# Banded attention with both triangles of scores in one tile: maxima and exponentials read out of PSUM

## The edit

The scores stay in PSUM. `copy_predicated` moves the upper triangle of the previous block's scores over the same triangle of the own block, so that one tile of 128x128 holds all that a row of blocks sees. Block 0, which has no previous block, gets an addition of -1e30 to that triangle instead, and its scores have only 128 columns. The maxima and the exponentials read this tile out of PSUM; the exponentials write 512 columns a part to SBUF in place of 1024. Normalising is one operation over 512 columns in place of four scalings. There are 4 transposes a part, into bank 2 alone. DVE then multiplies the turned tile by two 0/1 triangles, to separate own and previous block for the products with the values; ACT's `probs_out` is gone. Since the exponentials read the banks of the scores, PE waits for `exp_ready` where it waited for `masked`. On ACT `exps` of h0+1 moves ahead of the second `swap`, `exps` of h0+2 ahead of the first `gate`, and `exps` of h0+3 ahead of the second `gate`. The mask table of 1024 columns becomes four triangles of 128, and the SBUF tile of constants and its load become shorter.

```diff
@@ constants: K_LATER (col > row), K_EARLIER (row > col), K_OWN (row <= col), K_NONE (-1e30 where col > row)
-K_ALL = K_MASK + 2 * T
+K_LATER, K_EARLIER, K_OWN, K_NONE = (K_MASK + P * n for n in range(4))
+K_ALL = K_MASK + 4 * P
...
+        weights = [probs[s][:, 0:T].rearrange("p (a n j) -> p a n j", a=2, n=2) for s in range(2)]
+        probs_t = view(10496, 1024).rearrange("p (b a n i) -> p b a n i", b=2, a=2, n=2)
...
@@ ACT, exps
-                    p = probs[w][:, 256 * n:256 * (n + 1)]
-                    last = act.activation(p, p, ACT.Exp, bias=neg_m[w][:, n:n + 1], scale=HD ** -0.5,
+                    p, at = probs[w][:, P * n:P * (n + 1)], 256 * (n % 2) + P
+                    last = act.activation(p, pM[:, n // 2, at:at + P], ACT.Exp, bias=neg_m[w][:, n:n + 1], scale=HD ** -0.5,
                                           accum_out=row_sum[w][:, n:n + 1])
@@ ACT, middle and tail
                     split_weights(b + 2, 0, UP_UNIT)
+                    exps(h0 + 1, 1)
                     swap(b + 1, 1, g + 1, rope0 + 3, pA[1], P // 2)
-                    probs_out(h0, 0)
-                    exps(h0 + 1, 1)
                     split_weights(b + 2, 1, UP_UNIT)
+                    exps(h0 + 2, 0)
...
                     gate(0)
-                    probs_out(h0 + 1, 1)
-                    exps(h0 + 2, 0)
                     split_weights(b + 3, 0, UP_UNIT)
+                    exps(h0 + 3, 1)
                     gate(1)
                     swa_out(2 * (RH * l + i), 2 * i)
-                    probs_out(h0 + 2, 0)
-                    exps(h0 + 3, 1)
                     split_weights(b + 3, 1, UP_UNIT)
...
@@ DVE, maxima
-                mask = K[:, K_MASK + T * half:K_MASK + T * (half + 1)]
-                dve.tensor_tensor(probs[w].rearrange("p (a t) -> p a t", a=2), pM[:, 0:2, :],
-                                  mask.unsqueeze(1).broadcast_to([P, 2, T]), ALU.add).then_inc(masked, 1)
-                dve.wait_ge(masked, no + 1)
-                st.mark(dve.reduce_max(smax[w], probs[w].rearrange("p (n k) -> p n k", n=4), AX.X))
+                blocks = pM[:, 0:2, :].rearrange("p a (n b j) -> p a n b j", n=2, b=2)
+                later = K[:, K_LATER:K_LATER + P].bitcast(I32)
+                dve.sem_inc(carrier["dve"], 1)
+                if half:
+                    st.mark(dve.copy_predicated(blocks[:, :, :, 1, :], later.unsqueeze(1).unsqueeze(1).broadcast_to([P, 2, 2, P]),
+                                                blocks[:, :, :, 0, :]))
+                else:
+                    none = K[:, K_NONE:K_NONE + P].unsqueeze(1).broadcast_to([P, 2, P])
+                    dve.tensor_tensor(blocks[:, :, 0, 1, :], blocks[:, :, 0, 1, :], none, ALU.add)
+                    st.mark(dve.copy_predicated(blocks[:, :, 1, 1, :], later.unsqueeze(1).broadcast_to([P, 2, P]), blocks[:, :, 1, 0, :]))
+                st.wait()
+                st.mark(dve.reduce_max(smax[w].rearrange("p (a n) -> p a n", a=2), blocks[:, :, :, 1, :], AX.X))
@@ DVE, normalise
-                for n in range(4):
-                    p = probs[w][:, 256 * n:256 * (n + 1)]
-                    last = dve.tensor_scalar(p, p, rden[w][:, n:n + 1], None, ALU.mult)
-                last.then_inc(p_ready, 1)
+                p = probs[w][:, 0:T].rearrange("p (n k) -> p n k", n=4)
+                dve.tensor_tensor(p, p, rden[w].unsqueeze(2).broadcast_to([P, 4, P]), ALU.mult).then_inc(p_ready, 1)
@@ DVE, probs_out
-                dve.tensor_copy(probs_t[:, T + first:2 * T], pM[:, 3, first:T]).then_inc(pt_dve, 1)
+                dve.tensor_tensor(probs_t[:, 1], turned, own.unsqueeze(1).unsqueeze(1).broadcast_to([P, 2, 2, P]), ALU.mult)
+                if half:
+                    last = dve.tensor_tensor(probs_t[:, 0], turned, earlier.unsqueeze(1).unsqueeze(1).broadcast_to([P, 2, 2, P]), ALU.mult)
+                else:
+                    last = dve.tensor_tensor(probs_t[:, 0, :, 1, :], turned[:, :, 1, :], earlier.unsqueeze(1).broadcast_to([P, 2, P]), ALU.mult)
+                last.then_inc(pt_done, 1)
@@ PE, swa_scores and swa_transposes
-                        p = slice(HD * a, HD * (a + 1))
-                        last = pe.matmul(pM[:, a, 256 * n:256 * (n + 1)], sq[p, t, P * blk:P * (blk + 1)],
-                                         k_cur[p, P * blk:P * (blk + 2)], start=True, stop=True)
+                        p, first = slice(HD * a, HD * (a + 1)), 0 if blk else P
+                        last = pe.matmul(pM[:, a, 256 * n + first:256 * (n + 1)], sq[p, t, P * blk:P * (blk + 1)],
+                                         k_cur[p, P * blk + first:P * (blk + 2)], start=True, stop=True)
...
-                for a in range(2):
-                    for n in range(0 if half else 1, 4):
-                        last = pe.transpose(pM[:, 2 + a, P * n:P * (n + 1)], probs[w][:, T * a + P * n:T * a + P * (n + 1)], ident)
+                for n in range(4):
+                    last = pe.transpose(pM[:, 2, P * n:P * (n + 1)], probs[w][:, P * n:P * (n + 1)], ident)
@@ PE, middle; likewise for h0 + 2, h0 + 3 and, ahead of the retention scores, h0 + 4
-                    pe.wait_ge(masked, h0 + 1)
+                    pe.wait_ge(exp_ready, h0 + 1)
                     swa_scores(h0 + 1, 0, 1)
```

More of the change, by code:

```diff
@@ L64 @@
 LAG, SPREAD_AT = 3, 2
-LAYER_STEPS, FIRST_PAIR_STEPS = 142, 13
+LAYER_STEPS, FIRST_PAIR_STEPS = 158, 13
 TWO_PI = 6.283185307179586
@@ L101, in constants @@
         k[:, K_DECAY + h * T:K_DECAY + (h + 1) * T] = np.where(rel >= 0, np.exp(np.maximum(rel, 0) * log_gamma), 0.0) * P ** -0.5
[L102 to L108, removed]
+    row, col = p[:, None], p[None, :]
+    k[:, K_LATER:K_LATER + P] = col > row
+    k[:, K_EARLIER:K_EARLIER + P] = row > col
+    k[:, K_OWN:K_OWN + P] = row <= col
+    k[:, K_NONE:K_NONE + P] = np.where(col > row, MASKED, 0.0)
     return k
@@ L233, in decoder @@
         key_in, head_in = sem("key_in"), sem("head_in")
-        scores, masked, max_ready, exp_ready, p_ready = sem("scores"), sem("masked"), sem("max_ready"), sem("exp_ready"), sem("p_ready")
-        pt_ps, pt_act, pt_dve, o_ps, o_hi, o_done = (sem(n) for n in ("pt_ps", "pt_act", "pt_dve", "o_ps", "o_hi", "o_done"))
+        scores, max_ready, exp_ready, p_ready = sem("scores"), sem("max_ready"), sem("exp_ready"), sem("p_ready")
+        pt_ps, pt_done, o_ps, o_hi, o_done = (sem(n) for n in ("pt_ps", "pt_done", "o_ps", "o_hi", "o_done"))
         st_ps, st_done, y_ps, ysq, ysum, y_free, var_ps = (sem(n) for n in ("st_ps", "st_done", "y_ps", "ysq", "ysum", "y_free", "var_ps"))
@@ L1246, in normalise @@
                 st.wait()
-                for n in range(4):
-                    p = probs[w][:, 256 * n:256 * (n + 1)]
-                    last = dve.tensor_scalar(p, p, rden[w][:, n:n + 1], None, ALU.mult)
-                last.then_inc(p_ready, 1)
+                p = probs[w][:, 0:T].rearrange("p (n k) -> p n k", n=4)
+                dve.tensor_tensor(p, p, rden[w].unsqueeze(2).broadcast_to([P, 4, P]), ALU.mult).then_inc(p_ready, 1)
             def probs_out(no, half):
-                first = 0 if half else P
+                turned = pM[:, 2, :].rearrange("p (a n i) -> p a n i", a=2, n=2)
+                own, earlier = K[:, K_OWN:K_OWN + P], K[:, K_EARLIER:K_EARLIER + P]
                 dve.wait_ge(pt_ps, no + 1)
-                dve.tensor_copy(probs_t[:, T + first:2 * T], pM[:, 3, first:T]).then_inc(pt_dve, 1)
+                dve.tensor_tensor(probs_t[:, 1], turned, own.unsqueeze(1).unsqueeze(1).broadcast_to([P, 2, 2, P]), ALU.mult)
[4 more added lines that the diff above has]
+                last.then_inc(pt_done, 1)
             def swa_out(no, tile):
@@ L1487, in _ @@
                 split_weights(b + 2, 1, UP_UNIT)
-                with st.loop(0, RH - 1, 4 + 4 * 4) as i:
+                with st.loop(0, RH - 1, 4 + 4 * 5) as i:
                     middle(i)
@@ L1840, in middle @@
                     pe.wait_ge(y_free, 2 * n0 + 2)
-                    swa_transposes(h0, 0, 0).then_inc(pt_ps, 1)
+                    swa_transposes(h0, 0).then_inc(pt_ps, 1)
                     pe.wait_ge(rope_done, rope0 + 3)
-                    pe.wait_ge(masked, h0 + 2)
+                    pe.wait_ge(exp_ready, h0 + 2)
                     swa_scores(h0 + 2, 1, 0)
@@ L1848, in middle @@
                     probs_read(h0)
-                    swa_transposes(h0 + 1, 1, 1)
+                    swa_transposes(h0 + 1, 1)
                     swa_values(h0, 0).then_inc(pt_ps, 1)
-                    pe.wait_ge(masked, h0 + 3)
+                    pe.wait_ge(exp_ready, h0 + 3)
                     swa_scores(h0 + 3, 1, 1)
@@ L1875, in tail @@
                     swa_values(h0 + 1, 1).then_inc(o_ps, 1)
-                    swa_transposes(h0 + 2, 0, 0).then_inc(pt_ps, 1)
-                    pe.wait_ge(masked, h0 + 4)
+                    swa_transposes(h0 + 2, 0).then_inc(pt_ps, 1)
+                    pe.wait_ge(exp_ready, h0 + 4)
```

21 lines of the change are left out of this document (6 added, 15 removed).

## The program it belongs to

```
C = 128                                         # tokens are cut into 4 blocks of 128
k2 = [previous block | own block]; v2 alike     # 256 keys for each block of queries
scores = einsum(q, k2) * 64 ** -0.5
qi = arange(C)[:, None] + C; kj = arange(2 * C)[None, :]
band = (qi - kj >= 0) & (qi - kj < 128)         # row r sees keys > r of the previous block, keys <= r of its own
scores = where(band & block_valid, scores, -inf)    # block 0 has no previous block
m = max(concat([scores, sink])); p = exp(logits - m)
probs = p[..., :-1] / sum(p)
out = einsum(probs, v2)
```

## Where the time went without the edit

| | us |
|---|---|
| median of 3 runs | 2503.36 (2503.36 to 2503.6) |
| span of the profiled execution | 2502.6 |
| PE busy | 2472.2 |
| DVE busy | 1501.9 |
| ACT busy | 872.8 |

### Profiler output for the unedited kernel

The page is one execution under the profiler, slowest core; times in us unless marked ns, Lnnn a source line. Parts: engine busy times, 40 slices in busy tenths (PEclk is TensorE's granted clock), DMA queues, the critical chain, the costliest instruction groups (busy, mean ns, idle before and its releaser), DMA issues.

```text
span 2502.6 us, 35621 instructions
## 1 busy us (share of the span) xinstructions
PE 2472.2 (99%) x11468; PEld 2012.9 (80%) x11468; DVE 1501.9 (60%) x2297; ACT 872.8 (35%) x1326; POOL 210.6 (8%) x151
## 2 busy tenths in 40 slices
PE   7999999999999999999999999999999999999998
PEld 5888888877788878888878888887778888788887
DVE  5677778677643477433477677877775435633332
ACT  3222333555423343222332223345553223331332
POOL 0013002000000040000140000210100002200001
PEclk9999999999999999999999999999999999999999
DMA  7665664222134336433336656532222343333332
GB/s 245 195 190 171 187 182 149 85 67 59 54 92 132 96 90 197 139 101 100 102 97 198 186 173 199 165 114 81 59 59 68 92 134 93 90 105 88 96 105 80
DMA packets 488916, 307.31 MB, mean 123 GB/s; under 512 B 9000, under 2 KB 480376, under 8 KB 488184
## 3 DMA queue, kind: packets, MB, share of 16 engines
q1 hardware_dynamic: 420816, 238.73, 32.2%
q10 hardware_dynamic: 68008, 67.48, 8.5%
HBM read 299.89 MB, written 6.29 MB: 122 GB/s over the span
## 4 chain that ended last, share of the span: by engine, by line
PE 95%; DVE 2%; issue 1%; ACT 1%; DMA 0%; DVEq 0%; SPq 0%; ACTq 0%
PE ps_proj L1600 28%; PE ps_proj L1602 28%; PE ps_proj L1601 28%; PE ps_mid L1870 1%; PE ps_mid L1766 1%; PE ps_mid L1817 1%; PE ps_o L1787 1%; PE ps_mid L1819 1%; PE ps_mid L1818 1%; PE ps_mid L1774 1%; PE ps_mid L1862 1%; DMA sb_scratch<-in_x 0%; DVE sb_scratch L1017 0%; PE ps_small L1593 0%; ACT sb_w_hi L568 0%
## 5 line engine op out<-in xcount | busy, mean ns | idle before, releaser
L1600 PE MATMUL ps_proj<-sb_a_hi,sb_w_hi 128*128 128x512 f32 x1908 | 745.2, 391 | 2.1 <-ACT sb_scratch L681 1.7
L1602 PE MATMUL ps_proj<-sb_a_hi,sb_w_lo 128*128 128x512 f32 x1908 | 742.5, 389 | 0.0
L1601 PE MATMUL ps_proj<-sb_a_lo,sb_w_hi 128*128 128x512 f32 x1908 | 742.4, 389 | 0.0
L568 ACT ACTIVATE sb_w_hi<-sb_raw 128x1024 fp32r<-128x1024 f32 (+1 forms) x388 | 431.0, 1111 | 847.8 <-PE ps_proj L1602 815.8
L943 DVE TENSOR_TENSOR sb_w_lo<-sb_raw,sb_w_hi 128x1024 fp32r<-128x1024 f32 (+1 forms) x388 | 514.4, 1326 | 322.8 <-ACT sb_w_hi L568 315.0
L1600 PE MATMUL ps_proj<-sb_h_hi,sb_w_hi 128*128 128x512 f32 x1212 | 480.5, 396 | 5.9 <-DVE sb_h_lo L1025 3.9
L1602 PE MATMUL ps_proj<-sb_h_hi,sb_w_lo 128*128 128x512 f32 x1212 | 472.4, 390 | 0.0
L1601 PE MATMUL ps_proj<-sb_h_lo,sb_w_hi 128*128 128x512 f32 x1212 | 472.1, 390 | 0.0
L1600 PEld LDWEIGHTS ps_proj<-sb_a_hi,sb_w_hi 128*128 128x128 f32 x1908 | 358.4, 188 | 78.4 <-ACT sb_scratch L681 3.0
L1602 PEld LDWEIGHTS ps_proj<-sb_a_hi,sb_w_lo 128*128 128x128 f32 x1908 | 358.1, 188 | 74.8
L1601 PEld LDWEIGHTS ps_proj<-sb_a_lo,sb_w_hi 128*128 128x128 f32 x1908 | 358.3, 188 | 74.3 <-issue 0.5
(11 more groups left out here) (210 smaller groups left out, 1827.4 us busy)
## 6 DMA issues: line engine op xcount, KB each, us to landing
sb_raw<-in_ffn_w_up SPq DMA_DIRECT2D x176, 512.0 KB, 3.8
sb_scratch<-in_w_ada ACTq DMA_DIRECT2D x128, 512.0 KB, 4.2
sb_raw<-in_w_in SPq DMA_DIRECT2D x100, 512.0 KB, 3.8
sb_raw<-in_ffn_w_down SPq DMA_DIRECT2D x64, 704.0 KB, 4.4
sb_raw<-in_w_branch_swa SPq DMA_DIRECT2D x16, 512.0 KB, 3.6
sb_raw<-in_w_branch_ret SPq DMA_DIRECT2D x16, 512.0 KB, 3.5
sb_raw<-in_w_out SPq DMA_DIRECT2D x16, 512.0 KB, 3.6
sb_scratch<-in_w_ada SPq DMA_DIRECT2D x10, 512.0 KB, 7.4
```

Source lines behind the costliest of these rows:

```text
L568: act.activation(Whi[s][:, 0:n], raw[s][:, 0:n], ACT.Copy).then_inc(hi_ready, 1)
L1600: pe.matmul(bank, Whi[s][:, w], hi, start=first, stop=False)
L1601: pe.matmul(bank, Whi[s][:, w], lo, start=False, stop=False)
L1602: return pe.matmul(bank, Wlo[s][:, w], hi, start=False, stop=last)
```

## Forecast, written ahead of the run

PE bounds the kernel, busy throughout each head. New waits of 2.23 us a head against 1.73 saved lose 0.50, 4.0 in eight heads: span 2506.6, plus 0.8 outside it, 2507 us; range 2497 to 2516, the forecast's own 2502 to 2511.

## Measured

New time over old: 1.0028, so close to no change.

The changed kernel takes 2510.9 us, the median of its runs, against 2503.61 for the kernel before beside it: a ratio of 1.0028, with a 95% interval from 1.0018 to 1.0038, so 7.3 us slower. The forecast was 2507, within 0.2%; the measured 0.28% lies just over that line, inside the range and, by 0.1 us, inside the forecast's own 2502 to 2511. What PE lost in work was paid back in waits, as forecast, and somewhat more.

A forecast was written before the change was run, and what follows sets the result against it.

The forecast's parts named there:

- What PE loses: PE's work per head: 1.30 us less for transposes and 0.43 for smaller score blocks, together 1.73, 13.9 in eight heads.
- The pieces: Prices of DVE and ACT work between score parts: predicated copies 0.69 and 0.42 us, an exponential 363 ns, normalising 1.03.
- two-pass rival: Slower case: predicated copies take two passes, 1.22 and 0.69 us, adding 1.07 a head, 2516; chance 0.22 with all between.
- The increment ahead of the copy: DVE's semaphore increment before the predicated copy: its wait is long over, no cost; at 0.1 each, the sum 2.4 higher.
- The handovers: Four times a head, PE waits for exponentials before the next scores; chain against PE's meanwhile work gives waits totalling 2.23.
- B: From a head's second scores to its third: chain 7.93 us against PE's 7.24, so PE waits 0.69.
- fourth probs_out: Last triangle multiplication, behind rope and split, ends about when retention values need it; costed at nothing, possibly 0.2, 1.6 in all.
- D: From a head's fourth scores to the next head's first: 6.5 us against PE's 8.2, no wait, 1.7 to spare.
- A: From a head's first scores to its second: chain 7.68 us against PE's 7.33, so PE waits 0.35.
- C: From a head's third scores to its fourth: chain 9.03 us against PE's 7.84, so PE waits 1.19.
- 0.9 sooner: Second swap left ahead of the exponentials on ACT would start about 0.9 us sooner, but those exponentials up to 1.2 later.
- clock rival: PE's clock falls behind the new waits, one slow stretch of 6.7 us per head, 27 us more, 2533; chance 0.05.

The follow-up runs named there:

- e_splits: Changed kernel with all of DVE's weight splits behind the maxima and the fourth probs_out ahead of its split: 2489.38 us, ratio 0.9939.
- e_untrimmed: Changed kernel with the first score blocks in full again, block 0 computing 256 columns: 2511.23 us, ratio 1.0029.
- e_copy_twice: Changed kernel with each predicated copy done twice, one behind the other: 2532.85 us, ratio 1.0114.
- e_probs4: Changed kernel with only the fourth probs_out moved ahead of the weight split in front of it: 2509.7 us, ratio 1.0021.
- e_swap_first: Changed kernel with the exponentials of a head's second score part back behind the second swap on ACT: 2530.6 us, ratio 1.0099.
- e_act_order: Changed kernel with the exponentials of the second, third and fourth score parts back in their old places on ACT: 2554.91 us, ratio 1.0203.

## Afterwards

### Why the prediction held, and where its steps were off

- **What bounds the kernel.** Right: PE, and the moment at which DVE and ACT hand over. "Without a new wait the median would come to 2489.5": e_splits has 2489.4. That they agree so closely is in part luck, since the head gained 1.85 for 1.73 and the stand between the layers grew.
- **What PE loses.** 1.73 forecast, 1.85 in e_splits against before. But "nothing hides PE, so this gain is certain" was wrong as a sentence about a single edit: the smaller score blocks lie ahead of waits and gave nothing until these were gone (e_untrimmed).
- **The pieces.** Predicated copy 688 and 419 ns for the 0.69 and 0.42 taken; exponentials 360 for 363, with the row's 24 ns between the sources. By the Trainium skill, VectorE: DVE Perf Modes, section The TRN2 errata, 43 ns lie between them; with that the estimate would have been 495 - 43 - 108 = 344, and the trace doesn't agree. The two-pass rival fell with the copy's row. The increment ahead of the copy cost nothing, as taken: the copy starts at 542.81, 1.13 behind the split's start, as the next operation did before (1.14 in the earlier trace rows). Only in e_copy_twice, where the wait isn't over, did the wait and the increment together show, 0.10.
- **The handovers.** Chains 7.68, 7.93 and 9.03 forecast, 7.61, 8.04 and 9.04 measured; B's missing 0.11 lies in the swap: the exponentials end about 538.33, the rope behind the swap starts at 539.74, 1.4 later, where 1.15 and a signal were taken. The waits against PE's own work are 0.29, 0.87 and 1.27 where the forecast had 0.35, 0.69 and 1.19. Part of the difference is PE's side, whose pieces I added to 7.33, 7.24 and 7.84; e_splits has 7.32, 7.17 and 7.77. Durations of a modelled end and changes of work added one by one came out 0.15 too long, and every bit of that hides a wait.
- **The cost at nothing that wasn't.** The step that failed is the fourth probs_out, which "ends about when PE wants it for the retention values". PE lost 0.24 by it in the heads where a split stands ahead of it (e_probs4). The prediction priced that, 0.2 and 1.6 us in all, and left it in the range instead of the sum; by its own words the answer was undecided, and a tie of two ends is a cost rather than nothing. "If D or the retention values wait" was also one of its signs of being wrong, and that one came.
- **The sum.** 2.23 - 1.73 = 0.50 a head was forecast; 2.66 - 1.85 = 0.81 was measured. The 0.31 between them are 0.20 more of waits in A to C (B above all), 0.23 in D, and 0.12 more saved: the errors partly cancel, and that the time stayed inside 2502 to 2511 is partly luck. Eight heads at 0.81 make 6.5, and the traces have it: from the first scores to the stand between the layers 788.64 against 785.60, from the second loop's first scores to the end 802.28 against 798.85. The stand itself is 0.56 longer (below), which makes 7.0 of the 7.3; no run shows its cause.
- **The order on ACT.** C was forecast to pay for the move and B to gain by it, "0.9 sooner" against "1.2 later". e_swap_first has 1.2 off C at full clock (9.04 to 7.81) and 1.8 on B: the sign was right, the price of a late handover too low.
- **The clock rival** (0.05) fell for this change: the clock is 1.00 in every head of its two traces, with idle times up to 1.2. (One of its eight executions, of which no trace was kept, has a mean clock of 0.947 and took 2512.77, the longest by 0.4; what lay behind that isn't known.) By the Trainium skill, TensorE: Matmul & The Clock Gate, section A second HAM failure mode, such short idle moments could have made it swing; the traces of the changed kernel don't agree, those of e_swap_first (idle 2.60) and e_copy_twice (1.6) do. The chance was fair, yet the distance to that case was shorter than I thought.

### What to carry to other kernels

When a tile that PE refills is also where DVE and ACT now work in place, price the whole chain from handover to handover and then look for work in it that nobody waits for yet: here four weight splits of 1.13 us stood ahead of the maxima, and moving them behind, with the fourth probs_out ahead of its split, turned 0.28% slower into 0.61% faster. A saving on PE ahead of a wait is worth nothing until the wait is gone, so try edits of that kind together with the one that removes the wait. And give no zero to a piece that ends "about when" it is wanted.

### What the runs showed of the hardware that was not expected

**The clock behind waits of PE.** It fell to a mean of 0.71 to 0.83 over stretch C, with matmuls 0.43 apart in place of 0.23 (the 1.2 GHz level for part of it, 2.4 for the rest), behind idle times of 2.60 in seven heads of eight in e_swap_first. In e_copy_twice it fell once a head: over C (0.82) behind 1.6 in four heads, and early in D behind 1.7 to 2.0 in the four others. In e_act_order, with idle times of 2.61, 1.01 and 1.7 or 1.8 in every head, it fell over C in four heads (0.73 to 0.85), over D in three (0.95), and in one not at all. It stayed at 1.00 behind 0.8 and 1.2 in every head of the changed kernel, and over C behind 2.6 in one head of e_swap_first and four of e_act_order. So the length of the last wait alone doesn't decide it, and what does isn't settled by these runs.

**Between the layers.** PE stands without a shown cause where the loop over layers begins again. The last matmul ahead of it and the first ones behind it, in the changed kernel:

```profile
1267.07 0.39 PE L1603 MATMUL ps_proj<-sb_a_hi,sb_w_lo 128*128 128x512 f32 x1
1269.82 0.71 PE L1601 MATMUL ps_proj<-sb_h_hi,sb_w_hi 128*128 128x512 f32 x1 [2.36 <-issue]
1270.33 0.63 PE L1602 MATMUL ps_proj<-sb_h_lo,sb_w_hi 128*128 128x512 f32 x1
```

and in the kernel before:

```profile
1264.51 0.39 PE L1602 MATMUL ps_proj<-sb_a_hi,sb_w_lo 128*128 128x512 f32 x1
1266.70 0.49 PE L1600 MATMUL ps_proj<-sb_h_hi,sb_w_hi 128*128 128x512 f32 x1 [1.80 <-issue]
1267.03 0.39 PE L1601 MATMUL ps_proj<-sb_h_lo,sb_w_hi 128*128 128x512 f32 x1
```

From start to start that is 2.75 against 2.19. In the traces of the kernel before and its two variants here it is 2.0 to 2.2, in the eleven of the changed kernel and its variants 2.27 to 2.84, and in five of these eleven 8 to 16 matmuls behind it stood 0.43 apart, up to 3.3 us in all. In the first trace of the changed kernel it was eight, 1.6 us, so its span is longer than that of most of its runs. Why the stand is longer with the changed program was not tried.
